# Single-pass products in the first layer's head steps, reordered starts, and a halved tail

**Profile.** The page is one execution under the profiler, slowest core; times in us unless marked ns, Lnnn a source line. Parts: engine busy times, 40 slices in busy tenths (PEclk is TensorE's granted clock), DMA queues, the critical chain, the costliest instruction groups (busy, mean ns, idle before and its releaser), DMA issues. The chain is left out here.

```text
span 2128.7 us, 32848 instructions
## 1 busy us (share of the span) xinstructions
PE 2037.7 (96%) x12606; PEld 1830.4 (86%) x12606; DVE 1321.2 (62%) x2263; ACT 841.3 (40%) x1535; POOL 275.3 (13%) x382
## 2 busy tenths in 40 slices
PE   7999999999999699999959999999999799999998
PEld 7999999999999578788749999999999677777774
DVE  5466676645665676776656656776655576566664
ACT  5555543323231444444455434332212353344333
POOL 0000000000000421111100000000000453333222
PEclk9999999999999799999979999999999899999999
DMA  3121133443343554555332232344333544545442
GB/s 139 55 65 65 53 95 92 132 151 103 101 122 89 204 157 151 161 165 163 102 125 75 81 93 81 121 152 142 107 99 113 183 166 158 180 166 177 161 152 72
DMA packets 209221, 264.35 MB, mean 124 GB/s; under 512 B 48228, under 2 KB 156004, under 8 KB 207032
## 3 DMA queue, kind: packets, MB, share of 16 engines
q1 hardware_dynamic: 209080, 262.42, 38.5%
HBM read 172.39 MB, written 89.99 MB: 123 GB/s over the span
## 5 line engine op out<-in xcount | busy, mean ns | idle before, releaser
L568 DVE TENSOR_TENSOR pa_stage<-pa_ps,pa_stage 128x536 f32<-128x536 f32 x110 | 77.1, 713 | 122.6 <-PE pa_ps L535 112.1
L568 DVE TENSOR_TENSOR pc_stage<-pc_ps,pc_stage 128x536 f32<-128x536 f32 x110 | 77.1, 713 | 98.3 <-PE pc_ps L535 78.3
L382 PE MATMUL pa_ps<-a_XT_hi,pa_w_hi 128*128 128x358 f32 x576 | 133.2, 340 | 0.3 <-PEq L201 0.3
L382 PE MATMUL pa_ps<-a_XT_hi,pa_w_lo 128*128 128x358 f32 x576 | 125.9, 327 | 0.0
L382 PE MATMUL pa_ps<-a_XT_lo,pa_w_hi 128*128 128x358 f32 x576 | 125.8, 326 | 0.0
L535 PE MATMUL pc_ps<-c_XT_hi,pc_w_hi 128*128 128x268 f32 x384 | 110.2, 287 | 0.0
L535 PE MATMUL pa_ps<-a_XT_hi,pa_w_lo 128*128 128x268 f32 x384 | 110.1, 287 | 0.0
L535 PE MATMUL pc_ps<-c_XT_hi,pc_w_lo 128*128 128x268 f32 x384 | 110.1, 287 | 0.0
L535 PE MATMUL pc_ps<-c_XT_lo,pc_w_hi 128*128 128x268 f32 x384 | 110.1, 287 | 0.0
L535 PE MATMUL pa_ps<-a_XT_lo,pa_w_hi 128*128 128x268 f32 x384 | 110.0, 286 | 0.0
L535 PE MATMUL pa_ps<-a_XT_hi,pa_w_hi 128*128 128x268 f32 x384 | 109.8, 286 | 0.0
(11 more groups left out here) (589 smaller groups left out, 6122.7 us busy)
## 6 DMA issues: line engine op xcount, KB each, us to landing
pa_w_raw<-in_w_a SPq DMA_DIRECT2D x57, 512.0 KB, 4.6
pc_w_raw<-in_w_c SPq DMA_DIRECT2D x49, 512.0 KB, 4.5
scr_c<-pc_stage SPq DMA_DIRECT2D x48, 512.0 KB, 3.2
scr_a<-pa_stage SPq DMA_DIRECT2D x40, 512.0 KB, 3.2
mc_sample_state<-in_s SPq DMA_DIRECT2D x32, 512.0 KB, 4.5
out_s_s<-mc_sample_state SPq DMA_DIRECT2D x32, 512.0 KB, 2.7
ma_sample_state<-in_c SPq DMA_DIRECT2D x32, 257.0 KB, 4.1
out_c_s<-ma_sample_state SPq DMA_DIRECT2D x32, 257.0 KB, 2.9
```

The costliest lines, as they stand in the source:

```text
L382: ins = pe.matmul(self.ps[:, 3 * s + t, 0:TC], w[:, k, :], x[:, k, t * TC:(t + 1) * TC], start=(k == 0 and j == 0), stop=(k == KT - 1 and ...
L568: dve.tensor_tensor(dst, self.out(p, product), x, ALU.add).then_inc(self.added, 1)
```

**Timings so far.**

| what | value |
|---|---|
| time, median of 3 | 2133.11 us (2132.53 to 2135.07) |
| the profiled execution | 2130.55 us, span 2128.7 us |
| TensorE busy | 2037.7 us (96%) |
| VectorE, ScalarE, GpSimd busy | 1321.2 (62%), 841.3 (40%), 275.3 (13%) us |
| TensorE, VectorE busy from 850 to 900 us (mix stage, layer 1) | 49.84 and 36.56 us of 50 |
| the same from 900 to 950 us | 48.49 and 35.21 us of 50 |
| TensorE busy from 1650 to 1700 us (start of mix stage, layer 2) | 36.84 us of 50 |

**Reference program.**

```python
s = jnp.einsum('bhtd,bhjd->bhtj', qc, kc) * jnp.exp(D - mt[..., None])
num = w_inter[..., None] * jnp.einsum('bhvd,bhtd->bhtv', C, qc) + jnp.einsum('bhtj,bhjv->bhtv', s, vc)
den = w_inter * jnp.einsum('bhd,bhtd->bht', n, qc) + jnp.sum(s, axis=-1)
h = num / jnp.maximum(jnp.abs(den), jnp.exp(-mt))[..., None]
C_new = wC[..., None, None] * C + jnp.einsum('bhjv,bhjd->bhvd', vc * wk[..., None], kc)
n_new = wC[..., None] * n + jnp.einsum('bhj,bhjd->bhd', wk, kc)
...
mix = jnp.concatenate([hm, hl], axis=-1).astype(x.dtype)
out = jnp.einsum('ble,ed->bld', mix, w_out)
y = x + _rmsnorm(out, post_g).astype(x.dtype)
```

**Modification.** In the first layer's mix stage the three float32 products of each step (scores by values, and the two halves of the state update) become nine float32r products of high and low parts. ScalarE writes the high parts of values, weighted keys and scores (the last is a new operation), VectorE writes the three low parts in a new function `part_lows`, called ahead of the sample's updates; TensorE waits for `lows_ready`. The numerator and the normed head are written in place. In both layers the late output weights are loaded after the loads of step 0 instead of ahead of the steps. In the second layer the first keys, stacks and weight splits are ordered anew on ScalarE, VectorE and GpSimd, with two stacks ahead of the mask constants. In the tail (the last 48 rows of output) each half is summed, squared and multiplied by the gain on its own, and one operation follows the root instead of two.

```diff
@@ -1397,14 +1397,17 @@
         w = self.early if e in self.early.list else self.late
         return w.rows[:, w.list.index(e), :]
 
+    def split_w_hi_one(self, act, k, j):
+        e = self.order[4 * k + j]
+        if e in self.late.list:
+            act.wait_ge(self.late_in[self.late.list.index(e) // 2], 16)
+        else:
+            act.wait_ge(self.early.loaded, 16 * self.early.tiles // 2)
+        act.activation(self.w_hi[:, e, :], self.raw(e), ACT.Copy).then_inc(self.w_hi_ready, 1)
+
     def split_w_hi(self, act, k):
-
-        for e in self.order[4 * k:4 * k + 4]:
-            if e in self.late.list:
-                act.wait_ge(self.late_in[self.late.list.index(e) // 2], 16)
-            else:
-                act.wait_ge(self.early.loaded, 16 * self.early.tiles // 2)
-            act.activation(self.w_hi[:, e, :], self.raw(e), ACT.Copy).then_inc(self.w_hi_ready, 1)
+        for j in range(4):
+            self.split_w_hi_one(act, k, j)
 
     def split_w_lo(self, dve, k):
         for j in range(2):
@@ -1495,7 +1498,6 @@
         for half in range(2):
             act.wait_ge(self.m_used, self.used(4 * NC - 1) - 1 + half)
             act.activation(buf[0:LAST, half * 512:half * 512 + 512], ps[64:64 + LAST, 6 + half, :], ACT.Copy).then_inc(self.tail_low, 1)
-        for half in range(2):
             act.wait_ge(self.tail_sum, half + 1)
             act.activation(ps[0:LAST, 6 + half, :], buf[0:LAST, half * 512:half * 512 + 512], ACT.Square,
                            accum_out=self.stat[0:LAST, half:half + 1]).then_inc(self.squares, 1)
@@ -1505,16 +1507,16 @@
         st = self.stat
         for half in range(2):
             x = buf[0:LAST, half * 512:half * 512 + 512]
-            dve.wait_ge(self.tail_low, 2)
+            dve.wait_ge(self.tail_low, half + 1)
             dve.tensor_tensor(x, ps[0:LAST, 6 + half, :], x, ALU.add).then_inc(self.tail_sum, 1)
-        dve.wait_ge(self.squares, 18)
+            dve.wait_ge(self.squares, 17 + half)
+            dve.tensor_tensor(x, x, self.post[0:LAST, half * 512:half * 512 + 512], ALU.mult).then_inc(self.scaled, 1)
         dve.tensor_tensor(st[0:LAST, 2:3], st[0:LAST, 0:1], st[0:LAST, 1:2], ALU.add).then_inc(self.sq_sum, 1)
         dve.wait_ge(self.post_rstd, 2 * NC)
-        dve.scalar_tensor_tensor(out=buf[0:LAST, :], in0=buf[0:LAST, :], scalar=st[0:LAST, 4:5], in1=self.post[0:LAST, :],
-                                 op0=ALU.mult, op1=ALU.mult).then_inc(self.scaled, 1)
-        dve.wait_ge(self.scaled, 17)
+        dve.wait_ge(self.scaled, 18)
         dve.wait_ge(self.x_in, 16 * NC)
-        dve.tensor_tensor(self.yx[0:LAST, :], buf[0:LAST, :], self.yx[0:LAST, :], ALU.add).then_inc(self.y_ready, 1)
+        dve.scalar_tensor_tensor(out=self.yx[0:LAST, :], in0=buf[0:LAST, :], scalar=st[0:LAST, 4:5], in1=self.yx[0:LAST, :],
+                                 op0=ALU.mult, op1=ALU.add).then_inc(self.y_ready, 1)
 
     def load_x(self, sp, c, rows):
         if c:
@@ -1738,7 +1742,6 @@
                 load_head(1)
                 load_hl(0)
                 load_state(0)
-                O.load_late(sp)
                 projected(3)
                 O.load_post(sp, post_d)
                 O.load_x(sp, 0, P)
@@ -1753,6 +1756,8 @@
                         load_z(n + 1)
                     if n + 1 < UNITS:
                         load_state(n + 1)
+                    if n == 0:
+                        O.load_late(sp)
                     u = unit_of(n)
                     if u is not None:
                         store_state(u)
@@ -1806,18 +1811,19 @@
                         pe.wait_ge(state_ready, n - H + 1)
                         for d in range(2):
                             pe.matmul(ps[0:rows, 2, 0:MV], hin[s][:, d, 0:rows], cst[:, h, d, :], start=(d == 0), stop=(d == 1))
-                    pe.wait_ge(v_ready, n + 1)
-                    pe.wait_ge(sc_ready, n + 1)
+                    pe.wait_ge(lows_ready, n + 1)
                     pe.wait_ge(aux_read, aux_before(n))
-                    pe.matmul(ps[0:rows, 3, 0:MV], sc[0:rows, 0:rows], vv[0:rows, 0:MV], start=True, stop=True)
-                    pe.wait_ge(kw_ready, n + 1)
+                    for i, (x, v) in enumerate(((sc_hi, v_hi), (sc_hi, v_lo), (sc_lo, v_hi))):
+                        pe.matmul(ps[0:rows, 3, 0:MV + 1], x[0:rows, 0:rows], v[0:rows, :], start=(i == 0), stop=(i == 2))
                     if n:
                         pe.wait_ge(mp_ready, n)
                         pe.wait_ge(state_ready, n)
                     if n >= 2:
                         pe.wait_ge(s_ready, min(n - 1, UNITS))
                     for d in range(2):
-                        ins = pe.matmul(ps[:, 4 + d, 0:MV], kw[0:rows, d * P:(d + 1) * P], vv[0:rows, 0:MV], start=True, stop=True)
+                        for i, (k, v) in enumerate(((kw_hi, v_hi), (kw_hi, v_lo), (kw_lo, v_hi))):
+                            ins = pe.matmul(ps[:, 4 + d, 0:MV + 1], k[0:rows, d * P:(d + 1) * P], v[0:rows, :],
+                                            start=(i == 0), stop=(i == 2))
                     ins.then_inc(b_done, 1)
 
                 def part_c(n):
@@ -1931,13 +1937,15 @@
                     act.wait_ge(turned, n + 1)
                     if n:
                         act.wait_ge(b_done, n)
-                    act.activation(vv[0:rows, 0:256], ps[0:rows, 1, 0:256], ACT.Copy).then_inc(v_ready, 1)
+                    act.activation(v_hi[0:rows, 0:256], ps[0:rows, 1, 0:256], ACT.Copy)
                     act.wait_ge(ei_ready, n + 1)
                     act.activation(ee[0:rows, 0:rows], ei[0:rows, 0:rows], ACT.Exp).then_inc(e_ready, 1)
                     act.wait_ge(e_ready, n + 1)
 
-                    act.activation(kw[0:rows, :], ps[0:rows, 1, 256:512], ACT.Copy, scale=ee[0:rows, rows - 1:rows]
-                                   ).then_inc(kw_ready, 1)
+                    act.activation(kw_hi[0:rows, :], ps[0:rows, 1, 256:512], ACT.Copy, scale=ee[0:rows, rows - 1:rows]
+                                   ).then_inc(kw_hi_ready, 1)
+                    act.wait_ge(sc_ready, n + 1)
+                    act.activation(sc_hi[0:rows, 0:rows], sc[0:rows, 0:rows], ACT.Copy).then_inc(kw_hi_ready, 1)
 
                 def part_b(n):
                     c, h, rows = where(n)
@@ -2050,14 +2060,24 @@
                     dve.tensor_tensor(sc[0:rows, 0:rows], ps[0:rows, 0, 0:rows], ee[0:rows, 0:rows], ALU.mult
                                       ).then_inc(sc_ready, 1)
 
+                def part_lows(n):
+                    c, h, rows = where(n)
+                    dve.wait_ge(kw_hi_ready, 2 * n + 1)
+                    dve.tensor_tensor(v_lo[0:rows, 0:256], ps[0:rows, 1, 0:256], v_hi[0:rows, 0:256].bitcast(F32), ALU.subtract)
+                    dve.scalar_tensor_tensor(out=kw_lo[0:rows, :], in0=ps[0:rows, 1, 256:512], scalar=ee[0:rows, rows - 1:rows],
+                                             in1=kw_hi[0:rows, :].bitcast(F32), op0=ALU.mult, op1=ALU.subtract)
+                    dve.wait_ge(kw_hi_ready, 2 * n + 2)
+                    dve.tensor_tensor(sc_lo[0:rows, 0:rows], sc[0:rows, 0:rows], sc_hi[0:rows, 0:rows].bitcast(F32), ALU.subtract
+                                      ).then_inc(lows_ready, 1)
+
                 def part_num(n):
                     c, h, rows = where(n)
                     if n < H:
                         dve.wait_ge(b_done, n + 1)
-                        dve.tensor_copy(num[0:rows, :], ps[0:rows, 3, 0:MV]).then_inc(num_ready, 1)
+                        dve.tensor_copy(inter[0:rows, :], ps[0:rows, 3, 0:MV]).then_inc(num_ready, 1)
                     else:
                         dve.wait_ge(inter_ready, n - H + 1)
-                        dve.tensor_tensor(num[0:rows, :], inter[0:rows, :], ps[0:rows, 3, 0:MV], ALU.add).then_inc(num_ready, 1)
+                        dve.tensor_tensor(inter[0:rows, :], inter[0:rows, :], ps[0:rows, 3, 0:MV], ALU.add).then_inc(num_ready, 1)
                     dve.wait_ge(num_ready, n + 1)
 
                 def update(dst, scale):
@@ -2079,7 +2099,7 @@
                 def part_c(n):
                     c, h, rows = where(n)
                     dve.wait_ge(rstd_ready, n + 1)
-                    dve.tensor_scalar(gn[0:rows, :], gg[0:rows, :], sm[0:rows, 6:7], None, ALU.mult).then_inc(gn_ready, 1)
+                    dve.tensor_scalar(gg[0:rows, :], gg[0:rows, :], sm[0:rows, 6:7], None, ALU.mult).then_inc(gn_ready, 1)
 
                 def part_m(n):
                     c, h, rows = where(n)
@@ -2158,6 +2178,7 @@
                                       zs_in[g % 2][:], ALU.mult).then_inc(aux_read, 1)
                 part_a1(0)
                 part_a2(0)
+                part_lows(0)
                 O.split_w_lo(dve, 0)
                 dve.wait_ge(pool_chain, A_POOL_LINKS)
                 for n in range(NSTEP):
@@ -2169,12 +2190,13 @@
                     else:
```

(66 more changed lines are left out.)

**Outcome.** The edit cost 1.1% of the run time.

The changed kernel takes 2157.80 us, the median of 4 runs (2156.36 to 2159.75), beside 2134.09 us of the kernel before on the same chip (2132.53 to 2136.30). The ratio is 1.0112, 95% interval 1.0099 to 1.0124: it is 24 us slower. The profiled execution has a span of 2155.3 us against 2128.7, 26.6 us more.

A forecast was written before the change was run, and what follows sets the result against it. TensorE was taken to bound the first layer's mix steps, with VectorE close behind. Steps at about +2 us, starts at -6 and tails at -2 gave about -6 us, so 2127 us, range 2115 to 2140.

The forecast's parts named there:

- The low parts cost 1.2 us, and a slack of 1.1 takes them: First layer's mix steps: low parts and ScalarE wait add about 1.2 us on VectorE, just filling a plain step's 1.1 slack.
- Plain steps: First layer's mix stage: 28 steps each keep perhaps 0.2 us of TensorE's gain.
- Steps after a written block have no slack and grow by 0.9 us: First layer's mix stage: in eight steps the turning already waits 0.24 us, so each grows by about 0.9 us.
- The single-pass products: First layer's mix steps: three float32 products (1.40 us) become nine single passes (1.08), freeing about 0.33 us of TensorE each.
- The starts and tails return 8 us: Late weights and reordering return 2 us at the first start, 3 to 4 at the second; tails 2 in all.
- The last tail: Tails: one operation fewer behind the root saves about 1 us each.
- The way to the other side: Mix steps: smaller VectorE slack in most, low parts cost 0.4 us net in each of 36, little from starts: 2143 us.

**Why the prediction was wrong.**

**The outcome.** Forecast were 2127 us, 6 us faster, within 2115 to 2140; measured were 2157.8 us, 24 us slower. The main cause is VectorE's low parts (three subtractions a step) in the first layer's mix stage. With the three products of each step put back to float32 and the low parts out, all else of the change kept, the kernel took 2131.0 us. With the low parts made but the float32 products kept, it took 2155.2 us: 24.2 us for making the low parts. With the single-pass products kept, and the low parts and VectorE's wait for ScalarE left out, it took 2126.2 us. And 16.5 of the 24 us hang on a collision with GpSimd: with GpSimd's operation held back until the low parts were done, the changed kernel took 2141.4 us.

Steps are measured here from turning to turning, the product on TensorE that turns a step's normed head and waits for VectorE's update of the sample's state. In seven "written" steps the output of a block is written; in four "own" steps, three of them behind a written one, VectorE works on the scores of a sample group; a plain step is one of the shortest of the rest.

**"The low parts cost 1.2 us, and a slack of 1.1 takes them": they cost 1.65 us, and they overran it.** This is the step that failed most. The two low parts of values and keys were put at 0.8 us together and took 0.34 and 0.40 from start to start, and the wait for ScalarE's keys grew by 0.30. The scores' low part was put at 0.2 and took 0.61 to the next start. Its two inputs lie in SBUF, and in each of 31 steps GpSimd began a subtraction of its own 0.2 us ahead of it (912.60 and 912.78 in one step). With GpSimd held back the record fell from 0.696 to 0.282 us. The Trainium skill, page "SBUF — State Buffer", section "Who interferes with whom", says that a VectorE instruction with two SBUF inputs contends with a GpSimd one that reads SBUF, over ports that both share, and that the order of issue decides which one is blocked. The traces agree: the later one, VectorE's, became longer, GpSimd's kept its 0.73 us, and the two low parts with an input in PSUM kept their 0.425 and 0.475 us. In the step named, VectorE's record ended at 913.47, 0.14 us behind GpSimd's end at 913.33.

Before the change the sample's update ended 1.3 to 2.1 us ahead of the turning in 23 of 32 steps, and only 0.14 to 0.15 ahead in nine. At 1.65 us the addition used up nearly all of that: after the change it ended 0.14 to 0.16 us ahead in 25 of the 32. Plain steps, where 0.2 us of gain was forecast to be kept, stayed at 9.75 to 9.8 us, and three others grew from 9.75 to 10.36. The 20 steps that are neither first, written nor own grew by 0.7 us together.

**"Steps after a written block have no slack and grow by 0.9 us": right in kind, 1.5 us.** VectorE set the pace there already: from TensorE's last output product to the turning passed 0.63 us, against 0.23 in a plain step. The 0.9 was 1.2 less the 0.33 that TensorE gains. But a step that VectorE bounds keeps none of TensorE's gain, and the addition was 1.65. With the single-pass products kept and the low parts and VectorE's wait out, these steps took 10.89 us, just as before the change. The seven such steps grew by 10.5 us in all; the prediction had eight.

**The first steps were left out.** Steps 1 to 3 also split output weights on VectorE, and in two of them it set the pace before the change. They grew from 37.5 to 43.4 us, 5.9 us that no term of the sum had; their mean granted clock fell from 0.91 to 0.81 as well.

**The clock was left out.** In the 15 us around one turning where TensorE stood 1.89 us for VectorE, the granted clock was 0.77 instead of 1.00, the lower level of 1.2 GHz for a part of it. The own step behind it took 13.65 us, and one of the same kind at full clock 11.81. Two such dips lay between the first and the last steps, twice 1.84 us, some 4 of the 24. None was left there with GpSimd held back, nor with the low parts left out, so they are an echo of the main cause. The wait alone does not bring a dip: another turning had a wait of 1.90 us and a clock of 1.00. The four own steps grew by 7.2 us in all. Holding GpSimd back was expected to give 5 to 8 us and gave 16.5: it removed these dips too (the own steps fell from 51.4 to 45.5 us), and it also shortened the first steps (43.4 to 41.2), the written ones (87.0 to 84.9) and the other 20 (195.4 to 190.9).

**The single-pass products: right in kind, mis-sized.** 0.33 us a step was forecast, three float32 products at 1.40 us against nine single-pass ones at 1.08. From the start of the state products ahead of them to the first product behind them it was 2.17 us before and 1.95 after, 0.22 less. The float32 price was read too high: three of them took 1.30 us (890.52 to 891.82). With nothing in VectorE's way a plain step fell from 9.75 to 9.5 us.

**"The starts and tails return 8 us": 2.5 us, interval 0.9 to 4.9.** With the products put back, the rest of the change took the kernel from 2133.5 to 2131.0. The first step of the first layer's mix stage moved by nothing in the changed kernel and by 1.8 us with the products back; the start of the second layer's moved by 1.3 in the changed kernel. The last tail saved 0.1 us, not 1: from the last product's start to the store's issue it was 6.45 us before and 6.33 after. The operation that went from behind the root came back ahead of it, since the second half's sum and square now stand behind the first half's:

```profile
2146.21 0.68 DVE L1511 TENSOR_TENSOR first_head_c<-mc_ps,first_head_c 48x512 f32<-48x512 f32 x1 [4.80 <-ACT first_head_c L1500]
2147.68 0.68 DVE L1513 TENSOR_TENSOR first_head_c<-first_head_c,mc_post 48x512 f32<-48x512 f32 x1 [0.79 <-ACT mc_ps L1502]
2148.29 0.68 DVE L1511 TENSOR_TENSOR first_head_c<-mc_ps,first_head_c 48x512 f32<-48x512 f32 x1
2149.75 0.68 DVE L1513 TENSOR_TENSOR first_head_c<-first_head_c,mc_post 48x512 f32<-48x512 f32 x1 [0.79 <-ACT mc_ps L1502]
```

In this timeline of the changed kernel's VectorE, the second half's sum starts at 2148.29, 2.08 us behind the first's; before, both were done in one stretch of 1.28 us.

**The way to the other side**, VectorE's slack smaller in most steps than in the one read, had the right engine and the wrong reason. The slack that was read (1.35 us from the update's end to the turning's product) was among the smallest of the 23 steps that had any; the addition was larger than read. It was priced at 2143 us and had neither the collision nor the clock in it. With GpSimd held back, which takes both away, the kernel took 2141.4 us; that this is close to 2143 is in part luck.

**What stays open.** The changed kernel took 2.6 us more than the one with low parts and float32 products, though its TensorE work is shorter. The intervals of the two overlap. The one has two dips of the clock between the first and the last steps, the other has one, but no run sets the dips by themselves. Nor does a run show what makes a dip follow one wait of TensorE and not another of the same length. With the low parts moved behind the sample's update, and GpSimd still held back, the kernel took 2140.5 us, the same. The written steps were 10.89 us again, but the own steps took 54.7 us instead of 45.5 and three of them had dips of the clock, so that whether VectorE's whole load would have held the time at full clock is not shown.

**What to carry to other kernels.**

Moving work off the bounding engine by giving helpers to the next one pays only in steps where that engine has slack. So read, step by step, how far ahead of its waiter the other engine's last operation ends, and compare the smallest of these slacks with the addition; in a step with no slack nearly the whole addition is paid (1.5 of 1.65 us here), and the bounding engine's gain is not kept. Before adding an operation with two SBUF inputs to VectorE, look at what GpSimd runs at that moment; here one ordering wait on GpSimd was worth 16.5 us. And moving an operation behind a critical wait can only move the wait: here it went from the turning of the written step to the products of the next one, and the time stayed.

**What the runs showed of the hardware that was not expected.**

- A VectorE subtraction of 128x128 with both inputs in SBUF took 0.696 us beside a GpSimd subtraction of 128x256 that began 0.2 us ahead of it, and 0.282 us without it; those with an input in PSUM did not change (0.425 and 0.475 us). The GpSimd record was 0.72 to 0.75 us in both cases.
- Following two float32 products of 257 columns, the first single-pass product's record starts 0.19 us earlier than a float32 one's (0.68 against 0.87 us behind their start), and the second follows it after 0.31 us rather than 0.12. By the starts of the nine alone the group takes 1.27 us, but 0.19 of it belongs to the products ahead.
- Two waits of TensorE of 1.9 us, in stretches of 15 us with 11.50 and 12.21 us of TensorE's time busy, had a granted clock of 1.00 and of 0.77. Behind the second the step was 1.8 us longer.
